# Decoder block on 8 cores: one exponential for two heads, the key bias in weighted values, one query decay, a new order of phases

### What does this kernel compute?

```python
# forgetting attention: 8 heads of 64
c = jnp.cumsum(log_f, axis=-1)
logits = q @ k.T * scale + c[q] - c[k]        # causal mask, softmax
o = softmax(logits) @ v

# HGRN2, 4 heads of 128, in chunks of 64 positions
def step(state, inp):
    qc, kc, vc, lfc = inp
    cum = jnp.cumsum(lfc, axis=-2)
    decay = jnp.exp(jnp.where(tri[:, :, None], cum[t] - cum[s], -jnp.inf))
    o_intra = (scores(qc, kc, decay)) @ vc
    o_inter = (qc * jnp.exp(cum)) @ state
    last = cum[:, :, -1, :]
    k_dec = kc * jnp.exp(last[:, :, None, :] - cum)
    new_state = jnp.exp(last)[..., None] * state + k_dec.T @ vc
    return new_state, o_intra + o_inter
# o * rsqrt(mean(o*o) + eps) * norm_g * silu(hg); both mixers -> w_out
x = layer_norm(ALPHA * x + mix)
x = layer_norm(ALPHA * x + memory_cross_attention(x, mem))
x = layer_norm(ALPHA * x + conv_ffn(x))       # up 2 x 2816, conv 3, silu gate, down
```

### What was edited?

- Early ticks: the two heads' scores lie in one PSUM tensor of 1024 columns, and one exponential without bias covers both. The factor exp(Bk) of the key is put into V instead: for each group of four key tiles VectorE makes a weighted copy Vw of V and of its column of ones. The diagonal ticks stay as they were, with two exponentials and bias. ScalarE makes exp(Bk) once per block j.
- HGRN2: the query is decayed once, relative to the middle of its chunk (`qt`); the second decay `Ec` and `qe` are gone, and the states are multiplied by exp of the middle's cumulated decay in their cast on GpSimd.
- The copy of the turned keys and the squares of the output go from ScalarE to VectorE.
- TABLE has a row of its own for each of the 16 blocks (before, passes 1 and 2 shared theirs), with all times new; these numbers are left out below.
- Down projection: row tile t waits only for the column blocks that it reads; w_down is loaded in the first half of the up projection's tiles, two tiles per step. The last row tile's final operation and its store are in two halves, and VectorE's order of its last two tiles is other.

```diff
...
         p, j = n // 4, n % 4
-        for key, t in TABLE[(0, 4, 4, 8)[p] + j].items():
+        for key, t in TABLE[n].items():
             who = (p,) if key[0] in BY_PASS else (j,) if key[0] in BY_BLOCK else (p + 1,) if key[0] == "load_p" else (n,)
...
-        ps = [es.enter_context(nc.psum_tensor("ps%d" % i, [128, 512], F32)) for i in range(8)]
-        pb = [p.bitcast(BF16) for p in ps]
+        pairs = [es.enter_context(nc.psum_tensor("pp%d" % i, [128, 1024], F32)) for i in range(2)]
+        ps = [pairs[i // 2][:, 512 * (i % 2):512 * (i % 2) + 512] for i in range(4)]
+        ps += [es.enter_context(nc.psum_tensor("ps%d" % i, [128, 512], F32)) for i in range(4, 8)]
+        pb = [None] * 4 + [p.bitcast(BF16) for p in ps[4:]]
...
                 hmask = M("hmask", [128, 28, 8], F32)
-                PT = [M("PT%d" % i, [128, 512], BF16) for i in range(NPT)]
+                PT = [M("PT%d" % i, [128, 2, 512], BF16) for i in range(NPT // 2)]
+                Vw = [M("Vw%d" % i, [128, 4, 2, 65], BF16) for i in range(2)]
                 On = [M("On%d" % i, [128, 4, 128], BF16) for i in range(2)]
...
                 En = M("En", [128, 576], F32)
-                Ec = M("Ec", [128, 514], F32)
                 kd = M("kd", [128, 1024], BF16)
...
                 qt = M("qt", [128, 514], BF16)
-                qe = M("qe", [128, 514], BF16)
                 gf = [M("gf%d" % i, [128, 512], F32) for i in range(2)]
                 lg = [M("lg%d" % i, [128, 512], F32) for i in range(2)]
-                el = [M("el%d" % i, [128, 10], F32) for i in range(2)]
+                el = [M("el%d" % i, [128, 10, 2], F32) for i in range(2)]
                 kdT = M("kdT", [128, 8, 128], BF16)
...
                     return s, max(0, 128 * (s - 8 * j - 4)), s >= 8 * j + 4
...
+                def exp_of(t, x):
...
+                    n, s = STEPS[t]
+                    return (t, x) if step(n, s)[2] else (t, 1)
...
+                groups = [(n, g) for n in range(16) for g in range(2 * (n % 4) + 1)]
...
-                    e.tensor_copy(out=Sbf[:, a:b, :], in_=Sal[:, a:b, :]).then_inc(*state_b(n, k))
+                    e.tensor_tensor(out=Sbf[:, a:b, :], in0=Sal[:, a:b, :], in1=el[n % 2][:, a:b, 0:1].broadcast_to([128, b - a, 128]),
+                                    op=ALU.mult).then_inc(*state_b(n, k))
...
                     for x in range(2):
-                        i[x], before = sring.next(p_exp, t, x)
+                        i[x], before = sring.next(p_exp, *exp_of(t, x))
                         if before:
...
-                    if s >= 8 * j:
-                        e.wait_ge(*proj.past("vi", n, (s - 8 * j) // 4, s % 4 // 2))
+                    if not diag:
+                        if s % 4 == 0:
+                            e.wait_ge(*v_w.past(n, s // 4))
+                        v = Vw[groups.index((n, s // 4)) % 2][:, s % 4]
+                    else:
+                        e.wait_ge(*proj.past("vi", n, 1, s % 4 // 2))
+                        v = V1[p % 2][:, kt]
                     for x in range(2):
-                        e.wait_ge(*p_exp.past(t, x))
+                        if diag or x == 0:
+                            e.wait_ge(*p_exp.past(*exp_of(t, x)))
                         if s == first:
...
                         for q in range(off // 128, 4):
-                            mm = e.matmul(ps[4 + x][:, 65 * q:65 * q + 65], PT[(2 * t + x) % NPT][:, 128 * q - off:128 * q - off + 128],
-                                          V1[p % 2][:, kt, x, :], start=(s == 0), stop=(s == first - 1 or kt == first + q),
+                            mm = e.matmul(ps[4 + x][:, 65 * q:65 * q + 65], PT[t % (NPT // 2)][:, x, 128 * q - off:128 * q - off + 128],
+                                          v[:, x, :], start=(s == 0), stop=(s == first - 1 or kt == first + q),
                                           skip_group_check=True)
...
-                    e.wait_ge(*qtd.past("e", n))
+                    e.wait_ge(*qtd.past(n))
                     e.matmul(pt[:, 260:262], vt[n % 2][64:128, 3, :], sth[64:128, :], start=True, stop=False)
-                    e.matmul(pt[:, 260:262], Sbf[:, 1, :], qe[:, 0:2], start=False, stop=True).then_inc(*ho_ps(n))
+                    e.matmul(pt[:, 260:262], Sbf[:, 1, :], qt[:, 0:2], start=False, stop=True).then_inc(*ho_ps(n))
                 def pe_out(e, n):
...
                                      stop=False, skip_group_check=True)
-                        mm = e.matmul(pt[:, 64 * m:64 * m + 64], Sbf[:, 2 + m, :], qe[:, 2 + 64 * m:66 + 64 * m], start=False,
+                        mm = e.matmul(pt[:, 64 * m:64 * m + 64], Sbf[:, 2 + m, :], qt[:, 2 + 64 * m:66 + 64 * m], start=False,
                                       stop=True, skip_group_check=True)
...
                 def pe_squares(e, n):
                     pt = take(e, ("ss", n), ssl, n)
-                    e.wait_ge(*o_sq.past(n))
+                    e.wait_ge(*o_sb.past(n))
                     e.matmul(pt[:, :], ones_v[:], osq[:]).then_inc(*ss_ps(n))
...
                     kt, off, diag = step(n, s)
-                    if p == 0 and s == 0:
+                    if p == 0 and s == 8 * j + 4:
...
+                    if t >= NPT // 2:
+                        e.wait_ge(*pv.past(t - NPT // 2, 1))
+                    P = PT[t % (NPT // 2)]
+                    if not diag:
+                        e.wait_ge(*s_ps.past(t, 1))
+                        e.activation(out=P[:].rearrange("p x n -> p (x n)"), in_=pairs[t % 2][:], func=AF.Exp, scale=0.125).then_inc(*p_exp(t, 1))
+                        return
                     for x in range(2):
-                        no = 2 * t + x
-                        if no >= NPT:
-                            e.wait_ge(*pv.past((no - NPT) // 2, (no - NPT) % 2))
...
-                        e.activation(out=PT[no % NPT][:, 0:512 - off], in_=ps[sring.of.get((t, x), 0)][:, 0:512 - off], func=AF.Exp,
+                        e.activation(out=P[:, x, 0:512 - off], in_=ps[2 * (t % 2) + x][:, 0:512 - off], func=AF.Exp,
                                      scale=0.125, bias=Bk[j][:, kt, 2 * p + x:2 * p + x + 1]).then_inc(*p_exp(t, x))
...
                 def act_wq(e, j):
...
+                    m = 8 * j + 4
+                    e.activation(out=Bk[j][:, 0:m, :], in_=Bk[j][:, 0:m, :], func=AF.Exp).then_inc(*wqd("k", j))
                     e.activation(out=wq[j][:], in_=Bk[j][:, 8 * j + 4:8 * j + 8, :], func=AF.Exp, scale=-1.0).then_inc(*wqd(j))
...
-                    e.activation(out=el[n % 2][:], in_=chunks(R3[:])[:, 6:16, 63], func=AF.Exp).then_inc(*ends(n))
+                        for k in range(3):
+                            e.wait_ge(*state_b.past(n - 2, k))
+                    e.activation(out=el[n % 2][:], in_=chunks(R3[:])[:, 6:16, 31:64:32], func=AF.Exp).then_inc(*ends(n))
...
                 def act_pos(e, n):
...
                     if n:
-                        e.wait_ge(*qtd.past("e", n - 1))
+                        e.wait_ge(*qtd.past(n - 1))
                     e.activation(out=Ea[:], in_=R4[:, 62:576], func=AF.Exp).then_inc(*e_mid(n))
-                    e.activation(out=Ec[:], in_=R3[:, 510:1024], func=AF.Exp).then_inc(*e_cum(n))
...
                     e.activation(out=lg[n % 2][:], in_=lg[n % 2][:], func=AF.Ln, bias=1.0).then_inc(*lgd(n))
...
-                def act_keys_turned(e, n):
-                    e.wait_ge(*kt_ps.past(n))
-                    if n:
-                        e.wait_ge(*st_ps.past(n - 1, 2))
-                    e.activation(out=kdT[:].rearrange("p t n -> p (t n)"), in_=pb[bank_of["T", n]][:, :], func=AF.Copy).then_inc(*kdT_sb(n))
...
-                def act_square(e, n):
-                    e.wait_ge(*o_sb.past(n))
-                    if n:
-                        e.wait_ge(*ss_ps.past(n - 1))
-                    e.activation(out=osq[:], in_=osb[:], func=AF.Square).then_inc(*o_sq(n))
...
                 def dve_sum(e, n):
...
                     if n:
-                        e.wait_ge(*e_cum.past(n - 1))
...
+                        e.wait_ge(*tails.past("e", n - 1))
+                        e.wait_ge(*mids.past(n - 1))
                     else:
...
+                def dve_keys_turned(e, n):
+                    e.wait_ge(*kt_ps.past(n))
+                    if n:
+                        for m in range(3):
+                            once(e, st_ps, "e", n - 1, m)
+                            once(e, st_ps, n - 1, m)
+                    e.tensor_copy(out=kdT[:].rearrange("p t n -> p (t n)"), in_=pb[bank_of["T", n]][:, :]).then_inc(*kdT_sb(n))
...
                 def dve_qt(e, n):
...
-                        e.wait_ge(*st_ps.past("e", n - 1, 2))
-                    e.tensor_tensor(out=qt[:, 0:2], in0=qh[:, p, 2 * j:2 * j + 2], in1=Ea[:, 0:2], op=ALU.mult)
-                    e.tensor_tensor(out=qt[:, 2:514], in0=qr[:], in1=Ea[:, 2:514], op=ALU.mult).then_inc(*qtd("t", n))
...
```

(124 more changed lines are left out.)

190 lines of the change are left out of this document (79 added, 111 removed), and 136 rows, old and new, of the table TABLE.

### What did one profiled run look like?

One profiled execution on the slowest core, in us unless ns is written; L12 is line 12 of the kernel. 1 busy time (PEld: TensorE's weight loads), 2 busy tenths in 40 slices (PEclk: granted clock), 3 DMA queues, 4 the chain that ended last, 5 costly groups with the idle time before them and its releaser, 6 DMA issues.

```text
span 1414.2 us, 33832 instructions; the slowest of 8 cores (1397.4 to 1414.2 us)
## 1 busy us (share of the span) xinstructions
PE 1324.0 (94%) x10709; PEld 758.9 (54%) x10709; DVE 893.0 (63%) x1743; ACT 928.5 (66%) x1601; POOL 325.7 (23%) x372
## 2 busy tenths in 40 slices
PE   2899999999999999999699998999999999989997
PEld 1566656656655666555355553445555555534443
DVE  1666664676557746753387546988888888834434
ACT  0278886998989997999376554886666666621111
POOL 1212141223211411211111000015444545410000
PEclk9899999999999999996699999999999999999999
DMA  9481312622351515120576331333333333313232
GB/s 144 69 149 32 62 32 50 128 45 44 65 109 33 91 32 89 34 53 10 129 163 150 70 58 33 132 127 61 53 61 53 60 53 61 53 53 119 95 114 105
DMA packets 30825, 108.73 MB, mean 77 GB/s; under 512 B 3672, under 2 KB 4056, under 8 KB 25536
## 3 DMA queue, kind: packets, MB, share of 16 engines
q0 software_dynamic: 20704, 69.61, 28.7%
q1 hardware_dynamic: 9952, 36.95, 7.3%
HBM read 159.37 MB, written 16.78 MB: 125 GB/s over the span
## 4 chain that ended last, share of the span: by engine, by line
PE 46%; ACT 1%; issue 1%; DVE 1%; DMA 1%; POOLq 0%; ACTq 0%; POOL 0%; DVEq 0%
PE ps L1600 21%; PE ps L1550 18%; PE ps L1574 4%; PE ps L1502 1%; DMA at_WU<-wslab 1%; PE ps L1560 1%; ACT at_junk L1660 1%; PE ps L1517 1%; ACT at_xb L1672 0%; DVE at_y L1790 0%; PE ps L1585 0%; PE ps L1533 0%; DVE at_VW L1841 0%; DVE at_st L1794 0%; DVE at_xo L1814 0%
## 5 line engine op out<-in xcount | busy, mean ns | idle before, releaser
L905 ACT ACTIVATE sb_PT<-ps,sb_Bk 128x512 bf16<-128x512 f32 (+3 forms) x640 | 371.7, 661 | 57.2 <-PE ps L622 41.0
L1600 PE MATMUL ps<-at_XT,at_WU 128*128 128x413 bf16 (+1 forms) x1760 | 309.1, 338 | 0.9 <-DVE at_TA L1866 0.9
L1600 PEld LDWEIGHTS ps<-at_XT,at_WU 128*128 128x128 bf16 x1760 | 171.5, 98 | 137.4 <-issue 1.3
L1866 DVE SCALAR_TENSOR_TENSOR at_TG<-ps,sb_pp,at_TG 128x411 f32<-128x411 f32 (+1 forms) x220 | 140.9, 640 | 50.7 <-ACT at_TG L1739 50.7
L1491 POOL TENSOR_TENSOR at_H<-at_TG,at_TA 128x411 bf16<-128x411 f32 (+1 forms) x110 | 116.5, 1059 | 241.0 <-ACT at_TG L1747 238.9
L1550 PE MATMUL ps<-at_WD,at_H 128*128 128x512 bf16 x704 | 154.8, 384 | 4.7 <-POOL at_H L1491 4.7
L1866 DVE SCALAR_TENSOR_TENSOR at_TA<-ps,sb_pp,at_TA 128x411 f32<-128x411 f32 (+1 forms) x220 | 139.9, 636 | 5.4 <-ACT at_TA L1739 5.4
L649 PE MATMUL ps<-sb_V,sb_PT 128*128 128x65 bf16 x2368 | 127.7, 197 | 4.8 <-ACT sb_PT L905 2.6
L649 PEld LDWEIGHTS ps<-sb_V,sb_PT 128*128 128x128 bf16 x2368 | 104.3, 100 | 48.6 <-issue 26.4
L708 PE MATMUL ps<-sb_WA,at_xb 128*128 128x256 bf16 x1024 | 127.0, 279 | 1.6 <-DVE sb_oh L1221 0.5
L1739 ACT ACTIVATE at_TG<-ps,sb_pp 128x411 f32<-128x411 f32 (+1 forms) x110 | 76.3, 694 | 71.7 <-PE ps L1600 71.7
(11 more groups left out here) (225 smaller groups left out, 2085.6 us busy)
## 6 DMA issues: line engine op xcount, KB each, us to landing
at_xb<-xP POOLq DMA_DIRECT2D x32, 1024.0 KB, 9.3
at_WU<-wslab POOLq DMA_DIRECT2D x76, 256.0 KB, 4.2
at_xin<-xn SPq DMA_DIRECT2D x16, 512.0 KB, 3.9
x2s<-at_X SPq DMA_DIRECT2D x16, 512.0 KB, 2.7
at_xo_in<-x2s SPq DMA_DIRECT2D x16, 512.0 KB, 3.8
out<-at_xo SPq DMA_DIRECT2D x16, 512.0 KB, 2.8
at_WD<-w_down POOLq DMA_DIRECT2D x22, 256.0 KB, 3.6
sb_WB<-winB POOLq DMA_DIRECT2D x4, 1024.0 KB, 14.6
```

The lines of the kernel that those rows point to most:

```text
L905: e.activation(out=PT[no % NPT][:, 0:512 - off], in_=ps[sring.of.get((t, x), 0)][:, 0:512 - off], func=AF.Exp, scale=0.125, bias=Bk[j][:, ...
L1600: mm = e.matmul(ps[k][:, 0:w], WU[n % 4][:, c, :], XT[:, c, 411 * j:411 * j + w], start=(c == 0), stop=(c == NCH - 1))
L1866: e.scalar_tensor_tensor(out=buf[:, 0:m], in0=ps[ring.of.get(("u", i, j, br), 0)][:, c0:c0 + m], scalar=pp[:, cw:cw + 1], in1=buf[:, 0:m], ...
```

### How long did it take before?

| | |
|---|---|
| median of 3 runs | 1413.1 us (1412.65 to 1414.61) |
| the profiled execution | 1415.7 us; span of its slowest core 1414.2 us |
| spans of the 8 cores | 1397.4 to 1414.2 us |
| granted TensorE clock, mean per core | 0.969 to 0.981 |
| busy in the span: PE, DVE, ACT, POOL | 1324.0, 893.0, 928.5, 325.7 us |
| PE, down projection (L1550, all rows of that line) | 704 matmuls, idle before 4.7 us, for POOL at_H L1491 |

### Did it help?

New time over old: 0.9962, so close to no change.

| | before | changed |
|---|---|---|
| median of 5 runs | 1412.65 us | 1407.83 us |
| ratio | | 0.9962, interval 0.9949 to 0.9976 |
| spans of the 8 cores | 1397.4 to 1414.2 us, mean 1406.2 | 1393.7 to 1405.6 us, mean 1399.1 |
| granted clock per core | 0.969 to 0.981 | 0.982 to 0.988 |
| busy DVE, ACT, slowest core | 893.0, 928.5 us | 936.9, 842.0 us |

The change is faster, by 5 us where 23 were forecast. The ratios in this document leave out executions in which the cores of one die got a lower clock than the others. Five stretches, read from one traced execution of each kernel, tell where the time went. Each time is the mean of the eight cores, in us, and matmuls are taken by their starts; the mixers' end is the start of the next stage's first GpSimd instruction.

What follows compares the result with a forecast made beforehand. The prediction took TensorE to set the mixers' pace, with a nearly full ScalarE holding back some matmuls. Gains of 20 us (mixers), 3 us (down projection's waits) and 0.5 us (end) sum to 23.5 us: 1389.6, stated as 1390 us, range 1368 to 1411.

Steps and rivals of the forecast that it cites:

- ScalarE loses work, by 82 us in the exponentials: Mixers, 256 early ticks: two exponentials of 694 ns become one of about 1068 ns, 82 us of ScalarE work gone.
- TensorE's idle time and its matmuls' excess over 220 ns, 41 us together: Mixers: about 22 us idle plus 19 us over 896 projection matmuls (241 against 220 ns); half, 20 us, expected back.
- TensorE sets the pace in the mixers.: Mixers: TensorE is the limit, busy 95.9 and 97.3 us of two stretches of 100 us.
- VectorE takes 55 us more and isn't full: Mixers: copies, squares and weighted V less qe add some 55 us to VectorE's 60 to 66 busy us per 100.
- The other side of the prediction: Mixers: TensorE's waits for VectorE and the new order cost 29 us, giving 1419 us; slower by over 0.2%: chance 0.14.
- the down projection's waits give 3 us: Down projection's start: 4.7 us of waits for the last gate become about 1.5 us, 3 us less.
- the halved end gives 0.5 us: Kernel's end: halving the last row tile's final operation and store gives some 0.5 us.
- the mixers' 20 us: Mixers: the expected gain, half of 41 us of TensorE's idle time and slow projection matmuls.
- the same sum: Whole kernel: 20 us from the mixers, 3 from the down projection's waits, 0.5 from the end; 23.5 us gained.

### Why the prediction missed the size

The main cause of the outcome: the net gain comes from the down projection's waits, and the mixers gave nothing, because ScalarE held TensorE back in the last of their 16 blocks alone (worth 5 us with one exponential in the old kernel), and the changed kernel lost that again in blocks 5 to 12, which became 8.4 us longer. With only the down projection's waits and the loads of its weights changed, the kernel before became 7.8 us faster (ratio 0.9945, 0.9929 to 0.9961); the full change is 5.4 us faster (0.9962, 0.9949 to 0.9976). Its mixers end at 679.9 us in place of 677.5 (mean of eight cores in one execution of each; single cores from 5.5 us earlier to 8.0 us later).

- **Step: ScalarE loses work, by 82 us in the exponentials.** Right in kind, too large. One exponential of 1024 columns takes 1021 ns where two of 512 had 694 each, but neighbouring instructions overlap: 544 of 694 ns would be 378 us, and their busy time was 333.3 us. In busy time the 512- and 1024-column exponentials went from 333.3 to 251.1 + 20.2 us, 62 us less. The 16.6 us of turned keys, 10.4 of the second decay and 10.2 of squares left as well; the engine as a whole was busy 88 us less in the mixers (534.9 to 447.2, mean of the cores).
- **Step: TensorE's idle time and its matmuls' excess over 220 ns, 41 us together, are due to ScalarE, and half of it comes back (20 us).** This is the step that failed. With one exponential for both heads in the kernel before (the key bias of these ticks left out) and nothing new on VectorE, the ticks from the first block to the start of the last took 547.2 us in place of 547.9, and blocks 5 to 12 took 298.5 in place of 298.1. Only the last block, which has no further block's projections beside it, became shorter, from 42.8 to 37.0 us; there ScalarE had been idle for only 3.4 us. The projection matmuls' busy time was 242 ns each in the changed kernel and 241 before, though ScalarE was relieved: that was no waiting for ScalarE. The 220 ns that I measured it by was itself raised by the slow clock at the start of the down projection; without that it is 151.96/704 = 216 ns.
- **"TensorE sets the pace in the mixers."** Nearer the truth than the gain that was drawn from it. With 480 value matmuls left out the kernel was only 2.8 us faster, but these were worth 14 us of busy time, not the 26 of their mean. In blocks 5 to 12, where about 7 us of the 14 lie, 4.3 us were seen; with the one exponential added 4.6 us. In the last block nothing was seen of them: it took 42.8 us with and without, at ScalarE's pace and with TensorE at the lower clock for 22 us and then 29 us of it. What was wrong was to read TensorE's 2.7 to 4.1 idle us per 100 as time that ScalarE owed it. The Trainium skill, Perfetto Trace Analysis, section Identifying the Most-Contended Engine, says that the matmul busy share is a poor measure of how near TensorE is to its limit and names the weight loads' busy share among the measures to use instead. The trace has the two far apart, 61 us of 100 for the weight loads where the matmuls showed 96 to 97. But room of that size didn't show itself in the time: in blocks 5 to 12 it was matmuls, and not exponentials, whose removal made the kernel faster.
- **Step: VectorE takes 55 us more and isn't full.** The new work was priced right: 47.9 us of weighting, 11.0 of turned keys and 11.1 of squares, less the 14.1 us of the second decay's products; the engine as a whole was busy 44 us more in the mixers (399.7 to 443.9). That it isn't full was no comfort: it works in order, and with the weighting alone left out the changed kernel's mixers ended 4.6 us earlier, though VectorE was at 70 to 74 us in 100. TensorE's idle time in blocks 5 to 12 rose from 7.9 to 14.1 us, and these blocks became 8.4 us longer. On core 7, from 250 to 550 us, it rose from 7.1 to 13.4 us, in small waits, mostly for VectorE; with the weighting left out it was 14.1 us there, so in these blocks the weighting isn't the cause. The other side of the prediction, new waits for VectorE and a cost of the order, did come in part; it was priced as a rare case of 29 us and is a standing cost of less than that.
- **The new order of phases.** The prediction gave it no gain. With the same new work in the old order (the weighting placed by hand, other phases moved only where they would have stood still) the kernel took 1446.2 us against 1415.4 before, 1.0223, so the new order serves this split of work far better than that arrangement does. It also isn't free of cost: the changed kernel gains 4 us in blocks 0 to 4 and loses 8.4 in blocks 5 to 12, of which 0.6 us go with the weighting. How the remainder divides between the moved copies, the states' scaling on GpSimd and the order itself stays open, since the kernels with the copies put back on ScalarE ran into new waits of their own (1.021 and 1.024).
- **Step: the down projection's waits give 3 us.** Right in mechanism, mis-sized by more than half: they gave 7.4 us. From the start of the last up matmul to that of the first down matmul 5.15 us became 0.23, and the clock wasn't reckoned: after the 4.7 us of idle time on the slowest core the granted clock was 0.50 for over 5 us of matmuls, and the 704 down matmuls took 154.2 us in place of 151.7. The Trainium skill, TensorE: Matmul & The Clock Gate, section What's actually happening, tells of this gate between 1.2 and 2.4 GHz that goes by how busy the array has been. By that rule a gap costs more than its length, and the trace agrees: 4.9 us of gap and 2.5 us of slow matmuls.
- **Step: the halved end gives 0.5 us.** It gave 0.8 us (8.3 to 7.5 us from the last matmul's start to the end).

Put together: 8.2 us gained from the down projection to the end, 1.2 us between, 2.4 us lost in the mixers, 7 us in the mean of the cores' spans and 5.4 us by the ratio of the times. Had the mixers' 20 us been set to zero and the clock been counted, the same sum would have given about 1405 us (1413.1 less 7.4 and 0.5).

### What carries over to other kernels?

Before crediting an engine's relief, find the stretch in which that engine's result is the last to arrive. Here that was one block of 16: ScalarE's relief shortened the last block by 5.8 us and the 15 before it by 0.7 us in all. For the others it turned into idle time of ScalarE, and the work given to VectorE cost 4.6 us at the mixers' end with VectorE at 70 to 74% busy. A change that moves work between in-order engines needs its order made anew, and order and split should be judged as one. Count a TensorE gap as its length plus the stretch at the lower clock behind it: here 5 us of gap cost 7.4 us, and a few lines on its waits were worth more than all of the rest.

### What did the runs show of the hardware that was not expected?

- Gap and clock: 4.7 us without matmuls, then 0.50 granted for over 5 us of matmuls; 2.5 us lost per core beside the gap.
- In the mixers' last block TensorE was at the lower clock for 22 of 42.8 us, with one exponential for two heads for 6 of 37.0 us, with fewer value matmuls for 29 of 42.8 us; in blocks 5 to 12 of these three kernels it never was.
- A 1024-column exponential over two PSUM banks took 1021 ns, 981 ns in busy time, against 2 x 613 ns (333.3/544) for two of 512.
- Leaving out every fourth 65-column value matmul lowered the group's busy time by 30 ns for each, while the group's mean is 54 ns (127.7/2368): the mean of such a group isn't the price of each member.
- A copy of 1024 bf16 columns out of PSUM took 1037 ns on ScalarE and 688 ns on VectorE.
